# Block-sparse attention outputs with P as the stationary operand and a ones column in V

**Profiler page.** The page is one execution under the profiler, slowest core; times in us unless marked ns, Lnnn a source line. Parts: engine busy times, 40 slices in busy tenths (PEclk is TensorE's granted clock), DMA queues, the critical chain, the costliest instruction groups (busy, mean ns, idle before and its releaser), DMA issues.

```text
span 1687.4 us, 24023 instructions; the slowest of 8 cores (1669.1 to 1687.4 us)
## 1 busy us (share of the span) xinstructions
PE 1653.4 (98%) x8696; PEld 803.6 (48%) x8696; DVE 634.4 (38%) x1202; ACT 399.7 (24%) x692; POOL 114.9 (7%) x221
## 2 busy tenths in 40 slices
PE   8999999999999999999989999999999999999997
PEld 4444555555555444444444444444444444444443
DVE  3872112111112455555545435421221311312587
ACT  2210100010001555556645422411011011011000
POOL 3100000000000000000000010011110111100000
PEclk9999999999999999999999999999999999999999
DMA  9987255444464786656766362447466474542831
GB/s 139 181 163 135 70 100 97 85 90 86 90 124 101 149 151 143 131 143 163 168 108 149 74 107 43 76 75 125 76 100 105 76 131 71 79 76 44 256 150 75
DMA packets 80722, 190.08 MB, mean 113 GB/s; under 512 B 12704, under 2 KB 42016, under 8 KB 74720
## 3 DMA queue, kind: packets, MB, share of 16 engines
q0 software_dynamic: 31248, 110.18, 40.7%
q1 hardware_dynamic: 49360, 78.36, 16.1%
HBM read 273.09 MB, written 25.59 MB: 177 GB/s over the span
## 4 chain that ended last, share of the span: by engine, by line
PE 85%; DMA 10%; DVE 1%; issue 1%; SPq 1%; ACT 1%; POOL 0%; DVEq 0%; ACTq 0%; POOLq 0%
PE ps L584 32%; PE ps L784 10%; PE ps L639 10%; PE ps L624 9%; PE ps L794 7%; DMA rec_scr<-rq 4%; PE ps L568 3%; PE ps L560 3%; PE ps L679 3%; PE ps L664 2%; DMA R_P<-sel_scr 2%; PE ps L632 2%; PE ps L550 1%; PE ps L542 1%; DMA R_P<-wmv 1%; DMA sel_scr<-R_P 1%
## 5 line engine op out<-in xcount | busy, mean ns | idle before, releaser
L584 PE MATMUL ps<-R_XT,R_P 128*128 128x512 bf16 x3072 | 705.0, 379 | 1.6 <-DVE R_P L1214 0.9
L584 PEld LDWEIGHTS ps<-R_XT,R_P 128*128 128x128 bf16 x3072 | 298.0, 98 | 347.6 <-issue 7.1
L784 PE MATMUL ps<-R_Y,R_P 128*128 128x512 bf16 x768 | 168.4, 379 | 0.0
L639 PE MATMUL ps<-R_MG,R_P 128*128 128x512 bf16 x768 | 168.1, 379 | 0.0
L901 ACT ACTIVATE R_P<-ps 128x512 bf16<-128x512 f32 (+2 forms) x320 | 158.7, 566 | 39.1 <-PE ps L664 34.4
L624 PE MATMUL ps<-R_P,R_Y 128*128 128x384 bf16 x1024 | 167.7, 326 | 0.0
L936 ACT ACTIVATE R_P<-ps 128x512 f32<-128x512 f32 x96 | 57.3, 597 | 418.2 <-PE ps L584 418.2
L1285 DVE TENSOR_TENSOR rden<-ps,R_P 128x512 f32<-128x512 f32 x32 | 22.1, 692 | 320.1 <-PE ps L784 320.1
L1178 DVE TENSOR_TENSOR R_P<-R_P 128x512 bf16<-128x512 bf16 (+2 forms) x336 | 115.7, 372 | 46.5 <-ACT R_P L901 39.0
L624 PEld LDWEIGHTS ps<-R_P,R_Y 128*128 128x128 bf16 x1024 | 100.2, 98 | 67.1
L679 PE MATMUL ps<-R_P,R_MG 128*128 128x512 bf16 (+3 forms) x432 | 115.8, 312 | 14.5 <-DVE R_P L1178 14.4
(11 more groups left out here) (124 smaller groups left out, 1113.4 us busy)
## 6 DMA issues: line engine op xcount, KB each, us to landing
R_P<-wA POOLq DMA_DIRECT2D x96, 512.0 KB, 6.1
R_P<-xc POOLq DMA_DIRECT2D x8, 1536.0 KB, 14.6
R_P<-wbr POOLq DMA_DIRECT2D x48, 256.0 KB, 5.1
R_MG<-kT_scr SPq DMA_DIRECT2D x8, 1024.0 KB, 6.4
R_MG<-v_scr SPq DMA_DIRECT2D x8, 1024.0 KB, 9.5
kT_scr<-R_P SPq DMA_DIRECT2D x8, 768.0 KB, 4.2
v_scr<-R_P SPq DMA_DIRECT2D x16, 384.0 KB, 3.7
R_Y<-wA POOLq DMA_DIRECT2D x8, 512.0 KB, 18.0
```

Of the source, the lines that this page charges most:

```text
L584: i = h.matmul(PS[bank_of[name]][:, :], lhsT=ws[sl][:, kc, :], rhs=xT[:, kc, half * 512:(half + 1) * 512], start=kc == 0, stop=kc == 15)
L639: i = h.matmul(PS[b][:, :], lhsT=xc[g % 2][:, kc, t * 128:(t + 1) * 128], rhs=wB[:, half, kc, :], start=kc == 0, stop=kc == 15)
L784: i = h.matmul(PS[b][:, :], lhsT=wbr_sb[fc % 2][br][:, kc, :], rhs=Y[:, br * 8 + kc, half * 512:(half + 1) * 512], start=kc == 0, stop=kc ...
```

**Starting point.**

| what | value |
| --- | --- |
| time, median of 3 runs | 1686.99 us (1686.75 to 1690.35) |
| profiled execution | 1688.96 us, span of its slowest core (core 1) 1687.4 us |
| spans of the cores | 1669.1 us (core 5, clock 0.998) to 1687.4 us (core 1, clock 0.993) |
| PE, DVE, ACT, POOL busy | 98%, 38%, 24%, 7% |
| P times V (L679), x432 | 115.8 us busy, idle before it 14.5 us, of it 14.4 us until the mask product (L1178) |
| the same wait on core 5 | 2.7 us in 4 waits |
| scores (L664), x432 | 116.4 us busy |
| exponentials (L901), x320 | 158.7 us busy |
| mask products (L1178), x336 | 115.7 us busy |

**Task.**

```python
# per head: blocks of 256 keys, the 3 best past blocks by q . mean(k_block), and the own block (causal)
s_sel = einsum('bhqd,bhqrkd->bhqrk', qc, k_sel) * scale
s_own = einsum('bhqd,bhkd->bhqk', qc, k_own) * scale
logits = concatenate([s_sel..., s_own], axis=-1)
p = softmax(logits.astype(float32), axis=-1)
y_a = (einsum(p_sel, v_sel) + einsum(p_own, v_own)) * silu(z_a)
y_g = spatial_gating(u, v) * silu(z_g)
y_c = memory_attention(q_c, mem_k, mem_v) * silu(z_c)
merged = sum over branches of gates[branch] * (y @ w_branch)
x = layer_norm(alpha * x + merged @ w_out)
```

**Modification.** P becomes the stationary operand of the second product, 128 queries at a time, and V is streamed with a column of ones behind its 128 channels. Outputs then have the queries on the partitions with their sum beside them; four tiles of 129 columns don't fit in a bank, so the fourth tile of each half lies in a third bank. VectorE inverts the sums and divides there, four float32 transposes on TensorE turn the outputs back into a score bank, and VectorE multiplies by the gate from there. The products for the sums and their four transfers per half are gone, and the queue loads all masks straight behind the selection. V gets rows of 132 columns in SBUF and HBM, with ones set in the staging tiles. The projections are spread over other units, one half of one more is moved among them, and the products with V wait up to six units around the end of the first half. P has 15 buffers, not 16, each freed by its own unit.

```diff
+VW = 132
+
+
+def out_place(t):
+
+    return (2, 129 * (t // 4)) if t % 4 == 3 else (t // 4, 129 * (t % 4))
+
+
+def out_steps():
+
+    first, last = {}, {}
+    for ui, (half, _, parts) in enumerate(UNITS):
+        for n, (_, x0, x1) in enumerate(parts):
+            for t in range(x0 // 128, x1 // 128):
+                first.setdefault((half, out_place(t)[0]), (ui, n, t))
+                last[half, out_place(t)[0]] = (ui, n, t)
+    return set(first.values()), set(last.values())
+
+
+OUT_FIRST, OUT_LAST = out_steps()
+
+
+PV_AT = {ui: [ui - 4 - 2 * (16 <= ui)] for ui in range(4, 40) if ui not in (16, 17)}
+PV_AT.update({ui: [ui - 4] for ui in range(24, 40)})
+PV_AT.update({22: [16, 17], 23: [18, 19]})
+
+SIDE_0 = {ui: 2 if ui % 2 == 0 and ui < 10 else 1 for ui in range(11)}
+SIDE_1 = {ui: 3 if ui in (16, 17) else 2 if ui == 23 else 1 for ui in range(13, 24)}
+SIDE_2 = {ui: 2 if ui < 38 else 1 for ui in range(31, 40)}
...
-    v_d = nc.dram_tensor("v_scr", [8, 128, 32, 128], BF16).ap()
+    v_d = nc.dram_tensor("v_scr", [8, 128, 32, VW], BF16).ap()
     sel_d = nc.dram_tensor("sel_scr", [8, 128, 128], BF16).ap()
-    den_d = nc.dram_tensor("den_scr", [8, 2, 4, 512], F32).ap()
-    rec_d = nc.dram_tensor("rec_scr", [8, 2, 512], F32).ap()
...
-        pT = [P(kb, 512) for kb in (*range(28, 40), *range(18, 22))]
+        pT = [P(kb, 512) for kb in (*range(28, 40), *range(18, 21))]
+        identf = P(21, 128, F32)
...
-        dsb = [P(52 + 2 * i, 512, F32) for i in range(2)]
-        qT = [P(56 + 2 * i, 1024) for i in range(2)]
+        otok = [P(52 + 2 * i, 512, F32).rearrange("p (t d) -> p t d", t=4) for i in range(2)]
+        qT = [P(58 - 2 * i, 1024) for i in range(2)]
...
+            h.dma_start(out=identf, in_=ident_d).then_inc(l_identf.handle, l_identf.up(by=16))
             load_vh(0)
             for g in range(3, 8):
                 load_mask(0, g)
 
-            def turn_sums(hd, half):
...
-            for hd in range(8):
+            for hd in range(7):
                 nxt = hd + 1
-                turn_sums(hd, 0)
-                if nxt < 8:
-                    if hd >= 1:
-                        e.wait_ge(pe_att, "pv", hd - 1, group_of(NU - 1))
-                    load_kt(nxt)
-                    load_vh(nxt)
-                hand_round(hd, 0)
-                turn_sums(hd, 1)
-                if nxt < 8:
-                    store_sel(h, e, nxt)
-                    for g in range(3):
-                        load_mask(nxt, g)
-                hand_round(hd, 1)
-                if nxt < 8:
-                    for g in range(3, 8):
-                        load_mask(nxt, g)
+                if hd >= 1:
+                    e.wait_ge(pe_att, "pv", hd - 1, NU - 1)
+                load_kt(nxt)
+                load_vh(nxt)
+                store_sel(h, e, nxt)
+                for g in range(8):
+                    load_mask(nxt, g)
...
             def pv(hd, ui):
+
                 half, g, parts = UNITS[ui]
                 e.wait_ge(l_vh[hd % 2], hd)
                 if ui == FIRST[half]:
                     banks.take(e, (half,), ("o", hd, half), (dve_fin, hd, half, "o"))
+                    if hd >= 1:
+                        e.wait_ge(dve_fin, hd - 1, half, "o3")
+                    elif half == 0:
+                        banks.take(e, (2,), ("o3",), (dve_fin, 7, 1, "o3"))
+                    if half == 1:
+                        e.wait_ge(dve_fin, hd, 0, "o3")
                 e.wait_ge(dve_msk, hd, ui)
-                first, last = ui == FIRST[half], ui == LAST[half]
-                p, base = pT[(hd * NU + ui) % NP], 512 * half
+                p = pT[(hd * NU + ui) % NP]
                 c = 0
                 for n, ((kg, r), x0, x1) in enumerate(parts):
-                    end = last and n == len(parts) - 1
-                    h.matmul(PS[half][:, x0 - base:x1 - base], lhsT=vh_sb[hd % 2][:, k_pos(kg, r), :], rhs=p[:, c:c + x1 - x0], start=first and n == 0, stop=end)
-                    c += x1 - x0
-                if ui in GROUP_ENDS:
-                    sums(hd, GROUP_ENDS.index(ui))
-
-            def sums(hd, group):
...
-            e.wait_ge(dve_c, "ones")
+                    for t in range(x0 // 128, x1 // 128):
+                        b, o = out_place(t)
+                        i = h.matmul(PS[b][:, o:o + 129], lhsT=p[:, c:c + 128], rhs=vh_sb[hd % 2][:, k_pos(kg, r), 0:129],
+                                     start=(ui, n, t) in OUT_FIRST, stop=(ui, n, t) in OUT_LAST)
+                        c += 128
+                i.then_inc(pe_att.handle, pe_att.up("pv", hd, ui))
+
+            def turn_out(ring, hd, half):
+
+                e.wait_ge(l_identf)
+                e.wait_ge(dve_fin, hd, half, "o")
+                e.wait_ge(dve_fin, hd, half, "o3")
+                b = banks.take(e, ring, ("oT", hd, half), (dve_fin, hd, half, "y"))
+                for t in range(4):
+                    i = h.transpose(out=PS[b][:, t * 128:(t + 1) * 128], in_=otok[half][:, t, :], identity=identf)
+                i.then_inc(pe_att.handle, pe_att.up("oT", hd, half))
+
+            def spread(ring, name, c, half, counts, ui):
+
+                if ui in counts:
+                    k0 = sum(n for u, n in counts.items() if u < ui)
+                    proj(ring, name, c, half, range(k0, k0 + counts[ui]))
+
             for hd in range(8):
                 nxt = hd + 1
                 early, late = (("q", nxt), ("zg", nxt)) if nxt < 8 else (("qc", 0), ("qc", 1))
                 for ui in range(NU):
                     score(hd, ui)
-                    if ui < 4:
-                        proj((3,), *early, 0, range(4 * ui, 4 * ui + 4))
-                    elif 6 <= ui < 22:
-                        proj((3,), *early, 1, range(ui - 6, ui - 5))
-                    elif ui == 27 and nxt < 8:
+                    spread((3,), *early, 0, SIDE_0, ui)
+                    spread((3,), *early, 1, SIDE_1, ui)
+                    spread((3,), *late, 0, SIDE_2, ui)
+                    if ui == 28 and nxt < 8:
                         block_scores((3,), nxt)
-                    if ui >= LAG:
-                        pv(hd, ui - LAG)
+                    for done in PV_AT.get(ui, ()):
+                        pv(hd, done)
+                    if ui == 11 and hd >= 1:
+                        turn_out(SCORES, hd - 1, 1)
+                    if ui == 25:
+                        turn_out(SCORES, hd, 0)
                 for n in range(LAG):
-                    proj(SCORES, *late, 0, range(4 * n, 4 * n + 4))
+                    proj(SCORES, *late, 1, range(4 * n, 4 * n + 4))
                     pv(hd, NU - LAG + n)
-                proj(SCORES, *late, 1)
                 if nxt < 8:
...
+                if c == 0:
+                    turn_out(SIDE, 7, 1)
...
                         act_exp.handle, act_exp.up(hd, ui))
-                    if ui == 3 and nxt < 8:
+                    if ui == 10 and nxt < 8:
+                        if nxt == 1:
+                            for half in range(2):
+                                e.wait_ge(st_v[1][half], 7)
                         q_in(nxt)
-                    if ui == 3 and nxt == 8:
+                    if ui == 10 and nxt == 8:
                         qc_in(0)
...
+                    h.memset(vst[g][:, :, :, 128:VW], 1.0).then_inc(dve_c.handle, dve_c.up("vst ones", g))
...
-            def take_sums(hd, half):
...
+            def divide(hd, half):
+
+                up = lambda what: dve_fin.up(hd, half, what)
+                o3 = 129 * half
+                e.wait_ge(pe_att, "pv", hd, LAST[half])
                 if hd >= 1:
...
+                    e.wait_ge(pe_att, "oT", hd - 1, half)
+                h.reciprocal(out=rsum[:, half, 3:4], in_=PS[2][:, o3 + 128:o3 + 129]).then_inc(dve_fin.handle, up("r3"))
+                e.wait_ge(dve_fin, hd, half, "r3")
+                h.tensor_scalar(out=otok[half][:, 3, :], in0=PS[2][:, o3:o3 + 128], scalar1=rsum[:, half, 3:4], scalar2=None, op0=ALU.mult).then_inc(
+                    dve_fin.handle, up("o3"))
+                h.reciprocal(out=rsum[:, half, 0:3], in_=PS[half][:, 128:387:129]).then_inc(dve_fin.handle, up("r"))
+                e.wait_ge(dve_fin, hd, half, "r")
+                h.tensor_tensor(out=otok[half][:, 0:3, :], in0=PS[half][:, 0:387].rearrange("p (t d) -> p t d", t=3)[:, :, 0:128],
+                                in1=rsum[:, half, 0:3].unsqueeze(2).broadcast_to([128, 3, 128]), op=ALU.mult).then_inc(dve_fin.handle, up("o"))
+
+            def gate_out(hd, half):
                 cs = slice(half * 512, half * 512 + 512)
-                e.wait_ge(pe_att, "pv", hd, group_of(LAST[half]))
-                e.wait_ge(l_rec[half], hd)
-                if half == 1:
-                    e.wait_ge(dve_fin, hd, 0, "y")
-                elif hd >= 1:
-                    e.wait_ge(dve_fin, hd - 1, 1, "y")
```

(86 more changed lines are left out.)

21 lines of the change are left out of this document (removed).

**Estimate beforehand.** TensorE was taken as the limit in the attention stage; 1687 - 19 (products with ones) - 12 (waits) - 6 (clock) + 1 (ones column) + 5 (transposes) + 5 (lent bank) = 1661 us, leaned to 1659, range 1645 to 1674 us.

**After the run.** The kernel now needs 0.7% less time.

The changed kernel takes 1678.37 us (median of five) beside 1690.35 us for the kernel before on the same chip; the ratio is 0.993 with a 95% interval from 0.9912 to 0.9949. That is 12 us where 28 were forecast, outside the forecast range. (The median is over all runs; the ratio leaves out two disturbed ones.) The profiled execution took 1675.97 us.

What follows compares the result with a forecast made beforehand.

Steps and rivals of the forecast that it cites:

- The products with ones: Attention stage, TensorE: 384 products of ones with P vanish, 21.95 us busy, some 19 us saved without the overlap.
- The outputs in the new form: Product with V: up to four loads with 129 columns each cost about what 512 columns cost; ones column adds about 1 us.
- The rival by which the weight loads don't hide: Product with V: 1152 loads of P, 42 ns each unhidden, add 48 us, ending near 1709 us; chance of slower 0.05.
- The stalls: Attention stage, slowest core: sums through HBM hold the mask queue; without them 12 us of waits and 6 us of clock go.
- The transposes and the lent bank: Attention stage: 64 float32 transposes add likely 5 us (3.6 to 14); score bank lent twice a head adds 5 us.
- the further 2 us by which the forecast leaned below its sum: Whole kernel: 1659 us predicted, slightly under the sum of 1661 us, since part of the bank waits may hide.
- The prediction's second estimate, from a fast core: A core without the long waits: 1669 us less 19 for products with ones, plus 11 added, gives 1661 us.

**Why the prediction was right in direction and wrong in size.**

The forecast was 1659 us, 28 us less than before, within 1645 to 1674 us; measured were 1678.37 us beside 1690.35 us (ratio 0.993, 0.9912 to 0.9949).

**The main cause of the outcome.** The change gained through the end of a stall, and gave back through new waits and transposes what it saved by the products with ones. Before, the sums of P went to HBM and back. VectorE, whose program is in order, stood for the returned reciprocals, up to 5.04 us in one head, then for a mask 1.49 us, and TensorE stood 6.66 us for the mask product. With these transfers and the inversion alone left out of the kernel before, the ratio was 0.9889 (0.987 to 0.9908), the slowest core's span 1671.5 us instead of 1687.4 us, and the undisturbed head unchanged at 47.2 us; that is more than the whole change gave. In the changed kernel, nearly every head takes 47.97 us on every core, 0.75 us more than an undisturbed head of before. Both together are the result: 15 us less on core 1, 1 us more on core 5.

**The products with ones: right.** They were put at 19 us. Without them the kernel before (transfers, and VectorE's copies of the sums, left out too) has heads of 44.55 us, 2.65 us less, some 21 us in all.

**The outputs in the new form: right.** Four loads with 129 columns were to cost what one with 512 costs, and the ones column about 1 us in all. Eight take 0.45 us, 56 ns each. With the transposes and the lent bank left out, the first half projection put back and the block scores read one unit earlier, a head less its remaining waits (45.76 less 0.97 us) is 44.79 us, 0.24 us above the old form without its sums, 2 us in all. The Trainium skill, in "TensorE: Matmul & The Clock Gate", section "Wait — 56ns, not 53.3ns?", gives N / 2.4 GHz plus about 2.5 ns from start to start, once the clock is at 2.4 GHz, by which 129 columns would take 56.3 ns, an estimate; the trace agrees, with 56 ns. The rival by which the weight loads don't hide didn't come about: 1152 loads of 98 ns lie under the products.

**The stalls: right size, half of the mechanism.** 12 us of waits and 6 us of clock were counted for the slowest core. Without the transfers seven heads on core 1 took 331.67 us and not 350.85, 19.2 us less, of which 14.4 us were waits. The prediction named only the queue that the transfers hold, on which the masks come behind them. In the head with the longest wait that is what came last: the mask load was issued only when the store of the reciprocals had landed, which took 13.51 us, landed 8.28 us later, and VectorE stood for it for 1.49 us. What the prediction left out is that VectorE stands for the reciprocals themselves: for 5.04 us in that head, and in three others for 1.71, 1.86 and 2.91 us, with 0.20 us at most for a mask, where TensorE stood for 1.76, 2.20 and 2.96 us. Masks first on the queue was no cure: with five mask loads issued ahead of the reciprocals, the kernel took 1743.59 us, ratio 1.0293, VectorE waited 10.03 us at one time for the reciprocals, and the broadcast could follow their 2 KB store only after 18.15 us, with eight mask loads ahead. The Trainium skill, in "DMA: Bandwidth & Descriptors", section "Two DMAs through the same engine are not ordered", says that within one queue of one DMA engine descriptors start in order; the 18.15 us are in line with that, but no run tells this order apart from the load on the DMA engines.

**The transposes and the lent bank: a little small.** Four transposes take 0.44 us, 16 times, 7 us and not 5. The scores waited 6.5 us for the bank, not 5, so the further 2 us by which the forecast leaned below its sum, for waits that might hide, did not come. With both left out, a head was 1.34 us shorter.

**The step that failed: the sum had no term for where the projections went.** It put the new order at nothing and gave no reason. The change spreads the first half projection thinly over eleven units and puts another into the last units. The fifth score then comes before the first exponential is done (4.1 us of waits), and the other projection needs its bank before VectorE has read the block scores (5.2 us). With four products in each of the first four units again and the block scores read one unit earlier, the ratio was 0.9871 and not 0.993, and seven heads took 326.1 us, not 335.6: 9.5 us, the largest miss.

For seven heads on core 1 the terms as measured are 19.2 us for the stalls and 18.6 for the products with ones, less 1.7 for the new form, 5.7 for the transposes, 6.6 for the bank and 9.3 for the two new waits, a gain of 14.5 us; measured were 15.2 us (350.85 to 335.63). The median fell by 12 us only, against 28 forecast; the rest of the stage and of the program is not taken apart.

The terms for a head as measured: 44.55 us without sums, 0.24 for the new form, 0.88 for two sets of four transposes and 2.13 of waits make 47.80 us; 47.97 was measured, and the last 0.17 us are unassigned. The prediction's second estimate, from a fast core (1669 - 19 + 11 = 1661 us), went wrong by the same omission. The rest of the miss is small terms: 2 us of transposes, 1.5 of bank, 1 of the new form, the 2 us leaned below the sum, and a kernel before that took 1690 us beside the result and not 1687. How much of the remaining waits another order could hide wasn't tried.

**What to carry to other kernels.**

When a change takes work out of the engine that sets the pace, go through every unit of its new order and ask what the next instruction needs: here 2.65 us a head left TensorE, and 2.1 us of waits and 0.9 us of transposes came in. Work placed between short dependent steps is also the time in which the other engines catch up, so moving it is a change with a price of its own. And where the slowest of several cores is the metric, compare the best core before and after as well: here it took 1.0 us more, which told at once that the gain was the end of a stall.

**What the runs showed of the hardware that was not expected.**

- Float32 transposes of 128 x 128 cost 110 ns each from start to start (four in 0.44 us), twice a bfloat16 product of 128 columns (56 ns), and their weight loads last 141 ns, not 98; TensorE stood before none of the 64.
- After TensorE had stood for 6.66 us, its granted clock was 0.50 (1.2 GHz) from 882 to 886 us and 1.00 again from 890 us. The rows of before, in windows of that stretch (PE, PEld, DVE, ACT, POOL, then PEclk, the sixth figure after the length):

```profile
882.00:886.00 4.00, 3.52 (x24) 1.51 (x25) 2.78 (x8) 0.60 (x1) 0.00 (x0) 0.50 0.39 95
886.00:890.00 4.00, 4.00 (x18) 1.69 (x17) 1.80 (x6) 3.12 (x6) 0.12 (x1) 0.89 0.36 70
890.00:895.00 5.00, 5.00 (x40) 2.17 (x38) 3.75 (x10) 4.28 (x9) 0.41 (x1) 1.00 1.03 376
```

  The head with this stall was 8.75 us longer than an undisturbed one (55.97 against 47.22 us), so the clock added 2.1 us to the stand. Waits of up to 0.9 us in the changed kernel cost no clock: its slice from 850 to 900 us was granted 1.00. The length of one wait doesn't decide it alone: on core 1 of before a wait of 2.20 us left the clock at 1.00 (678 to 690 us), while on core 6 it was 0.52 from 683 to 686 us, behind a wait of 2.15 us.
- The 2 KB store of reciprocals held its queue for 2.99 us where nothing had been issued on it for 13 us (846.14 to 849.13 us on core 1 of before; the DMA engines were busy 5% of that time), for 13.51 us behind three mask loads (97% busy), and for 18.15 us behind eight (81%). Whether it waited for the order of its queue or for engines under load is not told apart.
